# SyncE's load order in a hybrid attention and delta-rule block: own slots, K and V weight blocks, row vectors and x's rows

**Trace summary.** One profiled execution on the slowest core, in us unless ns is written; L12 is line 12 of the kernel. 1 busy time (PEld: TensorE's weight loads), 2 busy tenths in 40 slices (PEclk: granted clock), 3 DMA queues, 4 the chain that ended last, 5 costly groups with the idle time before them and its releaser, 6 DMA issues.

```text
span 315.9 us, 4716 instructions; the slowest of 8 cores (309.8 to 315.9 us)
## 1 busy us (share of the span) xinstructions
PE 290.8 (92%) x1930; PEld 176.4 (56%) x1930; DVE 157.6 (50%) x316; ACT 117.7 (37%) x210; POOL 47.5 (15%) x31
## 2 busy tenths in 40 slices
PE   0799999999999999999996999998979999999992
PEld 0257785865677666666662557777835433333320
DVE  0832735885767999999960014869442200000001
ACT  2935456259676627442453312345210000000001
POOL 2008323231403033000095200001000000000000
PEclk9999999999999999999997899999999999999998
DMA  7997799973691633689988989999599999999980
GB/s 154 322 282 253 206 304 299 298 240 123 166 315 52 199 100 101 201 251 304 330 258 250 340 294 327 328 295 356 197 307 309 338 352 336 347 343 342 349 342 33
DMA packets 14789, 83.27 MB, mean 264 GB/s; under 512 B 2576, under 2 KB 2864, under 8 KB 6448
## 3 DMA queue, kind: packets, MB, share of 16 engines
q1 hardware_dynamic: 12816, 80.03, 78.6%
q10 hardware_dynamic: 1952, 2.94, 3.5%
HBM read 82.69 MB, written 0.28 MB: 263 GB/s over the span
## 4 chain that ended last, share of the span: by engine, by line
PE 45%; DVE 24%; DMA 18%; ACT 9%; issue 3%; SPq 0%; ACTq 0%; DVEq 0%
DMA arena<-w_own 10%; PE ps L452 10%; PE ps L409 8%; DVE arena L1240 6%; PE ps L464 5%; PE ps L816 4%; DVE arena L1360 4%; DMA arena<-scr_g 3%; DVE arena L1363 3%; DVE arena L1280 3%; DMA arena<-w_kv 3%; DMA scr_g<-arena 2%; PE ps L866 2%; PE ps L746 2%; PE ps L736 2%
## 5 line engine op out<-in xcount | busy, mean ns | idle before, releaser
L452 PE MATMUL ps<-arena 128*64 128x512 f32 x328 | 78.1, 603 | 4.2 <-issue 3.0
L409 PE MATMUL ps<-h_hi,w_hi 128*128 128x512 f32 x128 | 53.1, 414 | 1.7 <-DVE w_lo L1212 1.7
L409 PE MATMUL ps<-h_hi,w_lo 128*128 128x512 f32 x128 | 50.5, 395 | 0.0
L409 PE MATMUL ps<-h_lo,w_hi 128*128 128x512 f32 x128 | 50.4, 393 | 0.0
L452 PEld LDWEIGHTS ps<-arena 128*64 128x64 f32 x328 | 22.1, 137 | 44.3 <-issue 40.6
L1240 DVE SCALAR_TENSOR_TENSOR arena<-ps,arena 128x511 f32<-128x511 f32 (+2 forms) x48 | 35.9, 748 | 14.1 <-ACT arena L916 12.8
L365 POOL TENSOR_TENSOR w_lo<-arena,w_hi 128x1024 fp32r<-128x1024 f32 x11 | 26.5, 2405 | 89.4 <-ACT w_hi L904 89.4
L409 PEld LDWEIGHTS ps<-h_hi,w_hi 128*128 128x128 f32 x128 | 24.3, 190 | 16.7 <-issue 7.2
L409 PEld LDWEIGHTS ps<-h_hi,w_lo 128*128 128x128 f32 x128 | 24.3, 190 | 5.5
L409 PEld LDWEIGHTS ps<-h_lo,w_hi 128*128 128x128 f32 x128 | 24.4, 190 | 4.8 <-issue 0.2
L916 ACT ACTIVATE arena<-ps,arena 128x512 f32<-128x512 f32 x16 | 11.0, 685 | 36.8 <-DVE ps L1229 36.8
(11 more groups left out here) (223 smaller groups left out, 397.4 us busy)
## 6 DMA issues: line engine op xcount, KB each, us to landing
arena<-w_own SPq DMA_DIRECT2D x56, 1024.0 KB, 11.8
late<-w_own SPq DMA_DIRECT2D x9, 1024.0 KB, 13.6
arena<-w_kv SPq DMA_DIRECT2D x16, 512.0 KB, 5.5
arena<-x_t SPq DMA_DIRECT2D x4, 512.0 KB, 9.7
arena<-scr_g ACTq DMA_DIRECT2D x4, 512.0 KB, 11.2
late<-row_params SPq DMA_DIRECT2D x1, 768.0 KB, 8.7
arena<-consts ACTq DMA_DIRECT2D x1, 426.0 KB, 6.4
late<-scr_g ACTq DMA_DIRECT2D x1, 256.0 KB, 11.7
```

The source lines that it names most:

```text
L409: m = pe.matmul(out_ap, lhs[a], rhs[b], start=first and n == 0, stop=last and n == 2)
L452: m = pe.matmul(ps[64 * half:64 * half + 64, ACC_BANK[name], :], lhs(k), w[:, kk, 512 * half:512 * half + 512], start=k == 0, stop=k == to ...
```

**Old kernel.**

| what | value |
|---|---|
| median of 3 runs | 316.98 us (315.52 to 317.32) |
| the profiled execution: its own time | 317.73 us |
| its span on the slowest core (core 4) | 315.9 us |
| spans of the 8 cores | 309.8 to 315.9 us |
| core 3: span, mean granted clock | 309.8 us, 0.999 |
| core 4: span, mean granted clock | 315.9 us, 0.985 |
| TensorE busy | 290.8 us (92%) |
| VectorE, ScalarE, GpSimd busy | 157.6, 117.7, 47.5 us |
| moved by DMA | 83.27 MB, mean 264 GB/s |

**Reference program.**

```python
def hybrid_mixer(h, ...):                       # h = rms_norm(x), (1, 512, 1024) float32
    z = h @ w_in
    aq, ak, av, dqkv, db, da, dz, gate_logits = _split_cols(z, IN_SPLITS)
    y_att = sliding_window_sink_attention(aq, ak, av, attn_sinks)
    dqkv = jax.nn.silu(causal_short_conv(dqkv, conv_w))
    dq, dk, dv = _split_cols(dqkv, (DN_QK_W, DN_QK_W, DN_V_W))
    ...
    o = gated_delta_rule(dq, dk, dv, g, beta)   # chunked, one state of 128 x 128 per head, 8 heads
    ...
    gates = jax.nn.sigmoid(gate_logits + b_gate)
    g_att, g_dn = gates[..., :D_MODEL], gates[..., D_MODEL:]
    merged = g_att * (y_att @ w_branch_attn) + g_dn * (y_dn @ w_branch_delta)
    return merged @ w_out

x = x + hybrid_mixer(h, ...)
h = rms_norm(x, norm_mlp_w)
x = x + jnp.square(jax.nn.relu(h @ w_mlp_up)) @ w_mlp_down     # 1024 -> 4096 -> 1024
return rms_norm(x, final_norm_w)
```

**Patch.** Slot 14 goes ahead of weight block 14, slots 15 to 17 ahead of block 15, the row vectors ahead of slots 23 to 27 and of the wait for the last convolution, and x's own rows behind slot 27. No other engine's instructions differ.

```diff
             load_kv(13)
-            load_own(13)
+            load_own(13, 14)
             load_kv(14)
-            load_own(14)
+            load_own(15, 16, 17)
             load_kv(15)
-            load_own(*range(15, 23))
+            load_own(*range(18, 23))
+            sp.dma_start(lflat("bias", 3 * S), row_params).then_inc(rows_in, 16)
+            load_own(*range(23, 28))
             sp.wait_ge(conv_ok, N_KV)
             sp.dma_start(x1, x_own).then_inc(rows_in, 16)
-            sp.dma_start(lflat("bias", 3 * S), row_params).then_inc(rows_in, 16)
-            load_own(*range(23, N_SLOTS))
+            load_own(*range(28, N_SLOTS))
             sp.wait_ge(fin_ok, 1)
```

**Effect.** Change in run time: +1.7%.

The kernel took 322.06 us (median of 4 runs, 321.57 to 322.45) against 316.77 us before on the same chip (4 runs, 315.52 to 317.32): ratio 1.0172, 95% interval 1.0137 to 1.0206. The profiled execution took 322.31 us.

A forecast was written before the change was run, and what follows sets the result against it. TensorE was taken to bound the kernel almost everywhere, with SyncE's loads bounded by the ring more than the transfer. The 2.6 us of saved transfer counted as nothing: 317.0 + 0 gave 317.0 us, 8 times in 10 between 313.5 and 320.5.

The forecast's parts named there:

- 317.0 + 0: Whole kernel: the change was taken to add 0 us to 317.0 us, with nothing of the saved transfer left at the end.
- None of these slots is waited for by TensorE before the change: Slots 14 to 17 and 23 to 25: issued about 8 and 4 to 6 us sooner, but TensorE waited for none.
- the 3.00 us put down to issue: TensorE's pause at 167.59 us, 3.00 us long, in the middle of a slot that had landed, was put down to issue.
- strongest way to slower: Pause at 167.59 us: instructions share full transfer engines, so it grows from 3 to about 6 us; 320 us, chance slower 0.30.
- fills the transfer's idle time in 158 to 170 us: DMA engines in 158 to 170 us: loads issued sooner fill idle time, about 2.6 us of transfer.
- the 2.6 us of idle transfer time: Tail: nothing of 2.6 us is left, as SyncE waits 11.3 us for the last tile's recurrence before slot 39, until 224.4 us.
- The last weight block: Last weight block's load: it comes behind at most 3 MB more and has over 10 us to spare.
- The late x rows: x's rows, behind the moved slots: they land about 20 us later, still ahead of the sigmoids of the gates.

The follow-up runs named there:

- back part alone: Against the kernel before, only row vectors and slots 23 to 27 moved ahead of the convolution's wait, x's rows behind them: 323.47 us, ratio 1.0116.

**Why the prediction was wrong.**

The prediction was 317.0 us, 313.5 to 320.5 us; 322.06 us was measured, against 316.77 us for the kernel before on the same chip.

- **The main cause.** TensorE's instructions come in 16 KB blocks through the DMA engines that also load the weights. Its program needs one in the middle of `gd`'s last slot, at about 167 us. With the wait for the last convolution ahead of the row vectors, SyncE issued one 1 MB slot at 158 us and then nothing for 6 us, and TensorE paused 0.4 to 3.0 us for the block (median of eight cores 1.9 us). The change fills this gap with the row vectors (768 KB) and two more slots by 161 us. The pause grew to 4.3 to 5.6 us (median 4.9), and with it the granted clock fell from full to half, 1.2 GHz, on all eight cores; before, four cores kept it in this stretch. Putting this one wait back, with the rest of the change in place, left a pause of 0.3 to 1.7 us and gave a ratio of 0.9963 to the kernel before (0.9922 to 1.0004); making this part of the change alone gave 1.0116 (1.0058 to 1.0175). The early slots 14 to 17 alone left the pause at 0.3 to 2.0 us.
- **The step that failed** is the sum "317.0 + 0", which put the pause at nothing because TensorE waits for none of the loads that move ("None of these slots is waited for by TensorE before the change"). That is true and was not enough: the 3.00 us put down to issue, in a slot that had landed, was itself a wait for a transfer, and it grew. The prediction did name this as its strongest way to slower, with "the pause grows from 3 to about 6 us, and the time is 320 us", at a chance of 0.30. That the block of instructions would come later was right; it belonged in the sum. The reason given for it, that the transfer engines "are now full there instead of 0.67 busy", is not what the trace shows: they were 0.71 busy in 164 to 170 us.
- **What the sum should have held**, on the profiled slowest cores (4 before, 1 after): TensorE comes to the pause 0.24 us later (167.59 to 167.83), the pause takes 1.92 us more (3.00 to 4.92), and the first `dq` slot 1.02 us more (4.84 to 5.86), as more of it runs at the half clock. That is 3.18 us at the second `dq` slot (180.34 to 183.52) and still 3.18 us when slot 39 is issued (224.38 to 227.56). The last slot's matmuls start 4.58 us later (308.16 to 312.74). The last 1.4 us arise in the MLP, where the loads run at full rate; from slot 39's issue to there took 82.9 to 85.3 us on different cores of either kernel, so this part is not shown to belong to the change. Over all cores the median issue of slot 39 is 5.3 us later (221.8 to 227.0).
- **That the change "fills the transfer's idle time in 158 to 170 us" missed.** The early slots 15 to 17 emptied the queue ahead: the DMA share fell from 0.90 to 0.52 in 158 to 164 us and went from 0.67 to only 0.71 in 164 to 170 us. The early slots moved idle time, and the row vectors and slots 23 to 27 went out right ahead of the instructions.
- **That the 2.6 us of idle transfer time would save nothing at the end held as a mechanism.** Slot 39 waits for the recurrence's last tile, and its issue moved with TensorE, not with the queue. The last weight block was not delayed in TensorE's work, as forecast: it starts at 152.79 us on core 1 after and 152.55 us on core 4 before. The late x rows cost nothing that shows: with the convolution's wait put back they go out at 175.92 us, GpSimd waits 16.8 us for them (20.2 us with the whole change), and no time is lost.
- **How much the loads may be held back.** With slot 22 and all behind it held until `gd`'s last slot was consumed, the pause vanished and slot 39 went out at 219.6 us, but the kernel took 322.95 us (ratio 1.0102 to the kernel before on its chip, 1.0039 to 1.0165): TensorE then waited 7.4 us for slots in the MLP. TensorE and the loads end this kernel nearly together, so here time taken from either side was lost.

What stays open is how the loads delay the block: the share of busy DMA engines hardly rose, and a part of the delay may come from ScalarE's load of small packets in the same stretch. With that load moved behind the pause the median pause was 3.4 us, on another chip, and the ratio 1.0106.

The Trainium skill (Runtime: NRT & Kernel Launch, Instruction fetch mechanics) says that the sequencer refills its instructions in 16 KiB blocks through a DMA queue of its own while it executes, and that the cost of a block boundary is mostly hidden. The trace agrees on the block (15 packets, 0.25 MB) and not on the cost at this boundary, which was 0.4 to 5.6 us. The Trainium skill (DMA: Bandwidth & Descriptors, Queues, rings and completion order) says that each DMA engine takes its queues in turn, a packet at a time; from that one would expect a lone packet in a queue of its own to wait only briefly. The trace shows it starting up to 3.1 us after TensorE had run dry; when it was asked for is not recorded, so what happens between request and start stays open.

**What to carry to other kernels.**

A gap in the DMA traffic can be doing work: look in the page's queue table for the instruction queue and in the chain for "issue" in the middle of a run of matmuls whose data has landed, and ask what will be in the queues when the next block of instructions is due. Bursts of small matmuls use up instructions fastest (here some 520 matmuls and weight loads in the 12 us from 158 us, against 73 in the 8 us ahead of them), so just there a wait that looks idle on the loading engine may be what lets the instructions through. Before removing it, price the pause and the clock that falls with it; and when a wait is put in for that purpose, check that the loads can catch up.

**What the runs showed of the hardware that was not expected.**

- The 16 KB instruction packet at the pause took 0.9 to 2.8 us to move, and TensorE resumed 1.0 to 1.6 us after its end on every core of the six kernels that have the pause.
- The pause goes with the loads issued ahead of it: none where the slot of 158 us and all loads behind it were held until 167 to 170 us; 0.3 to 3.0 us in the three kernels that issue one 1 MB slot at about 158 us and the next loads at 164 us (the kernel before, the early slots alone, the wait put back); with the row vectors and three slots issued within 3 us (3.8 MB) 3.0 to 4.5 us (back part alone), 4.3 to 5.6 us (whole change) and 2.3 to 4.1 us (whole change, ScalarE's load later).
- Behind pauses of 3.7 us and more the granted clock was at half on every core; behind pauses of up to 1.5 us it was full until 175 us on every core, and fell to half there on two cores of the kernel with the early slots alone, with second pauses of 1.8 and 2.6 us at 173 us; between, some cores fell and others did not (3.01 us: 1.00 on core 0; 1.69 us: half at 171 to 173 us on core 7, both before the change).
- ScalarE's load of 256 KB in 1,024 small packets took 11.7 us to land before (core 4) and 23.7 us after (core 1), though no other engine waited for it.
